# Two rows of a down matrix on one partition in a one-core decoder layer

## The diff under test

The down matrix has 256 rows, one for each hidden unit. Before, rows p and 128 + p lay on partition p, and a load brought two packets of 4 KB to each partition. Now rows 2p and 2p + 1 lie there, and a load brings one packet of 8 KB. Hidden unit 2p + j must then lie on partition p of half j, so ACT's copy of bank 5 reads every second column: for gate and up alike it writes first the even units and then the odd ones. The bytes, the products and their order stay.

```diff
         def load_down(eng, i, e):
-            eng.dma_start(down_w[i], a["w_down"][0, e].rearrange("(j p) n -> p j n", j=2)).then_inc(dn_in[i], 16)
+            eng.dma_start(homes[i][:, 2 * KT * HID:], a["w_down"][0, e].rearrange("(p j) n -> p (j n)", j=2)).then_inc(dn_in[i], 16)
...
-            sp.dma_start(down_spare, a["w_down"][0, EB + 2].rearrange("(j p) n -> p j n", j=2)).then_inc(s["third_down_in"], 16)
+            sp.dma_start(heads[:, KT * HID:], a["w_down"][0, EB + 2].rearrange("(p j) n -> p (j n)", j=2)).then_inc(s["third_down_in"], 16)
...
-                        sp.dma_start(down_w[r], a["w_down"][0].rearrange("e (j p) n -> p (e j) n", j=2)[:, bass.ds(2 * e, 2), :]).then_inc(dn_in[r], 16)
+                        sp.dma_start(homes[r][:, 2 * KT * HID:],
+                                     a["w_down"][0].rearrange("e (p j) n -> p e (j n)", j=2)[:, bass.ds(e, 1), :]).then_inc(dn_in[r], 16)
...
-                    act.copy(u_sb, B[5][:, :]).then_inc(s["u_ready"], 1)
+                    act.copy(u_sb.rearrange("p (g j n) -> p g j n", g=2, j=2),
+                             B[5][:, :].rearrange("p (g n j) -> p g j n", g=2, j=2)).then_inc(s["u_ready"], 1)
```

## The program it belongs to

```python
def one_block(args):
    toks, eid = args
    xb = h[toks]
    a = xb @ w_gate[eid]          # 1024 x 256
    u = xb @ w_up[eid]            # 1024 x 256
    return (jax.nn.silu(a) * u) @ w_down[eid]     # 256 x 1024
```

## The kernel as it stood

| | before |
|---|---|
| median of 3 runs | 366.81 us (366.29 to 368.23) |
| profiled execution, its own time | 366.42 us |
| span of the profile | 364.4 us |
| PE busy | 335.3 us (92%) |
| ACT busy | 108.9 us (30%) |
| DMA packets and bytes | 26681, 117.37 MB |
| packets under 2 KB, under 8 KB | 6176, 18464 |
| chain that ended last, by engine | PE 67%, DMA 19%, DVE 6%, ACT 3% |

### Profiler output for the unedited kernel

The page is one execution under the profiler, slowest core; times in us unless marked ns, Lnnn a source line. Parts: engine busy times, 40 slices in busy tenths (PEclk is TensorE's granted clock), DMA queues, the critical chain, the costliest instruction groups (busy, mean ns, idle before and its releaser), DMA issues.

```text
span 364.4 us, 6134 instructions
## 1 busy us (share of the span) xinstructions
PE 335.3 (92%) x2256; PEld 191.8 (53%) x2256; DVE 146.6 (40%) x436; ACT 108.9 (30%) x291; POOL 61.7 (17%) x117
## 2 busy tenths in 40 slices
PE   8999999598999999999999999999896797598794
PEld 8544455356654446856556574565452363263552
DVE  3002756856843456326525234352251161135213
ACT  4006255445732026033132231413111221122210
POOL 0061956355773000000000000400000000000000
PEclk9999999989999998999999999999898799989998
DMA  8899500008961999579999999999999999999913
GB/s 302 323 416 417 208 0 2 1 2 322 383 235 32 420 426 419 202 273 387 417 420 422 421 420 419 418 414 416 416 419 420 416 416 419 418 419 416 411 57 120
DMA packets 26681, 117.37 MB, mean 322 GB/s; under 512 B 5664, under 2 KB 6176, under 8 KB 18464
## 3 DMA queue, kind: packets, MB, share of 16 engines
q1 hardware_dynamic: 26224, 116.81, 79.4%
q10 hardware_dynamic: 432, 0.22, 0.2%
HBM read 115.97 MB, written 1.05 MB: 321 GB/s over the span
## 4 chain that ended last, share of the span: by engine, by line
PE 67%; DMA 19%; DVE 6%; ACT 3%; issue 2%; POOL 2%; SPq 1%; DVEq 0%; ACTq 0%; POOLq 0%
DMA ring<-in_w_up 19%; PE bank L1014 12%; PE bank L881 8%; PE bank L765 7%; PE bank L1041 6%; PE bank L970 5%; PE bank L1024 5%; PE bank L1052 5%; PE bank L772 4%; PE bank L746 3%; PE bank L947 2%; PE bank L796 1%; ACT zone L639 1%; PE bank L939 1%; PE bank L802 1%
## 5 line engine op out<-in xcount | busy, mean ns | idle before, releaser
L1014 PE MATMUL bank<-ring,x_sb 128*32 128x512 f32 x432 | 56.9, 648 | 12.9 <-DMA ring<-in_w_up 12.9
L1422 DVE COPY zone<-bank 32x256 f32<-32x256 f32 x64 | 26.7, 417 | 72.8 <-PE bank L1041 72.3
L715 ACT COPY zone<-bank 128x512 f32<-128x512 f32 x32 | 18.7, 585 | 78.0 <-PE bank L1014 76.3
L1024 PEld LDWEIGHTS bank<-const,zone 128*128 128x128 f32 x256 | 31.6, 191 | 14.3 <-ACT zone L715 9.8
L1024 PE MATMUL bank<-const,zone 128*128 128x32 f32 x256 | 33.0, 273 | 2.1 <-ACT zone L715 2.1
L706 ACT COPY zone<-bank 32x256 f32<-32x256 f32 x64 | 23.3, 364 | 32.7 <-PE bank L1041 32.3
L970 PE MATMUL bank<-zone,actT 128*128 128x128 f32 x256 | 32.3, 280 | 0.0
L1041 PE MATMUL bank<-ring,zone 128*32 128x256 f32 x432 | 30.2, 399 | 1.7 <-DVE zone L1415 1.7
L970 PEld LDWEIGHTS bank<-zone,actT 128*128 128x128 f32 x256 | 29.8, 192 | 3.1 <-issue 2.2
L772 PE MATMUL bank<-ring,actT 128*128 128x512 f32 x64 | 29.9, 614 | 0.0
L1014 PEld LDWEIGHTS bank<-ring,x_sb 128*32 128x32 f32 x432 | 12.3, 113 | 33.2 <-issue 17.1
(11 more groups left out here) (211 smaller groups left out, 390.5 us busy)
## 6 DMA issues: line engine op xcount, KB each, us to landing
ring<-in_w_gate SPq DMA_DIRECT2D x27, 1024.0 KB, 17.6
ring<-in_w_up SPq DMA_DIRECT2D x27, 1024.0 KB, 20.0
ring<-in_w_down SPq DMA_DIRECT2D x27, 1024.0 KB, 17.8
ring<-in_w_in SPq DMA_DIRECT2D x8, 512.0 KB, 11.2
ring<-in_w_out SPq DMA_DIRECT2D x2, 2048.0 KB, 19.7
ring<-in_w_in SPq DMA_DIRECT2D x8, 464.0 KB, 8.4
zone<-in_w_gate SPq DMA_DIRECT2D x2, 1024.0 KB, 10.5
zone<-in_w_up SPq DMA_DIRECT2D x2, 1024.0 KB, 13.2
```

The source lines that it names most:

```text
L715: act.copy(u_sb, B[5][:, :]).then_inc(s["u_ready"], 1)
L1014: ins = pe_.matmul(B[5][C * j:C * j + C, :].rearrange("p (g n) -> p g n", g=2), xg[:, k, C * i:C * i + C], weights[:, k, :, :], start=(k < ...
L1024: ins = pe_.matmul(B[6][:, C * c:C * c + C], u_sb[:, P * c:P * c + P], const[:, CS:CS + C], start=True, stop=True)
L1422: ins = dve.tensor_copy(y_sb[C * i:C * i + C, 256 * q:256 * q + 256], B[7][C * q:C * q + C, 0:256])
```

## On the chip

Change in run time: -0.41%.

| | before | after |
|---|---|---|
| median of 22 runs each | 367.04 us (365.34 to 369.0) | 365.42 us (363.12 to 367.98) |
| ratio, 95% interval | | 0.9959 (0.9939 to 0.9978) |
| profiled execution, its own time | 366.42 us | 366.13 us |
| span of the profile | 364.4 us | 364.2 us |
| DMA packets | 26681 | 22585 |

The kernel became 0.4% faster, 1.5 us by the ratio. The forecast had been 366.9 us, with no change as the likeliest outcome. The two profiled executions differ by 0.2 us only, less than the medians do, so where the 1.5 us come from has to be read inside them.

What follows compares the result with a forecast made beforehand. From 240 us on the experts' stretch was taken as bound by the weight loads, not TensorE. The sum was 366.8 us - 0.3 (DMA rate) + 0.4 (ACT's copy) = 366.9 us, range 364.5 to 369.0 us.

Steps and rivals of the forecast that it cites:

- 0.3 us gained at the DMA rate: Over the 160 us before 317 us: gain in rate put at 0, within 0.5%, 0 to 0.8 us; summed as -0.3 us.
- What bounds the stretch: Experts from 240 us on: bound by the weight loads, not TensorE; transfers at a share of 1.02 and 418 GB/s.
- A 4 KB packet is carried as fast as an 8 KB one: Down loads: about 4 KB packets at 30 us moved 423 GB/s, against 418 GB/s for the mixture, so no rate gain.
- The way to the faster side: Down matrices' third of 160 us: 8 KB packets save 2%, 1.1 us and more, ending near 364.5 us; faster 0.22.
- ACT's strided copy: Last four experts: ACT's copy, 0.59 us each, reads PSUM at stride two; 0.1 us more per copy, 0.4 us in all.
- The tail: Last four experts: paced by TensorE and the engines between its products; last gate-up product at 349.34 us, transfer share 0.15.

## Looking back

### Why the forecast of no change was wrong

The forecast was 366.9 us, a net +0.1 us on 366.8 us: 0.3 us gained at the DMA rate (a value inside its bounds of 0 to 0.8 us, without a reason of its own) and 0.4 us lost on ACT. The measured ratio is 0.9959 (0.9939 to 0.9978), 1.5 us less. With the two terms as the runs show them, 1.3 us gained and nothing lost, the sum would have been 365.5 us; 365.42 us were measured. (The 366.8 us were the median of 3 runs; 22 runs of the kernel before, beside the changed one, gave 367.04 us.)

**What bounds the stretch: right.** The weight loads set the time of the experts from 240 us on. The loads in fact kept the DMA engines full from about 174 us, at a share of 101.4% before and 101.0% after, and the gain accrues over all of it.

**"A 4 KB packet is carried as fast as an 8 KB one": wrong, and this is the step that failed.** It was read from one stretch, 30 to 34 us, at 423 GB/s with packets of about 4 KB, set against 418 GB/s of the mixture in the experts' part (one third of the bytes in packets of 4 KB, two thirds in packets of 8 KB). The stretches on either side of it in the same trace, before the change, say something else:

```profile
25.00:30.00 5.00, 5.00 (x14) 2.47 (x13) 0.00 (x0) 0.00 (x0) 0.00 (x0) 1.00 1.03 408
30.00:34.00 4.00, 4.00 (x11) 1.90 (x10) 0.00 (x0) 3.16 (x14) 0.00 (x0) 1.00 1.03 423
34.00:38.00 4.00, 4.00 (x10) 1.71 (x9) 3.39 (x7) 2.96 (x8) 2.79 (x4) 1.00 1.02 414
```

The last two columns are the engines' share and GB/s. Together the three give (5 x 408 + 4 x 423 + 4 x 414) / 13 = 414 GB/s, below the mixture. So short a stretch can't carry the argument: in the changed kernel's stream, nearly all of it in 8 KB packets at 422 GB/s, pieces of 3.5 us read from 409 to 432 GB/s. The single packets settle it: the median is 159 ns for 4 KB and 309 ns for 8 KB, so two packets of 4 KB take 318 ns, 2.9% more than one of 8 KB. The Trainium skill, page "DMA: Bandwidth & Descriptors", section "Why small descriptors are slow (HBM only)", states a fixed overhead of about 3 cycles for each packet beside the beats of 32 B. This case agrees that there is a fixed cost. Its size here is about 9 ns; by an estimate with that page's beat that is the time of some 8 beats (8192 B are 256 beats in 300 ns, 1.17 ns each), more than the 3 cycles stated there, and the measurement decides. It still shows at 4 KB.

**The main cause.** Each down matrix gives an engine 8 packets fewer, 8 x 9 ns = 0.072 us. Between 174 and 315 us 18.3 down matrices pass through full engines: 1.3 us. The last wait for a load ended at 317.01 us before, and at 315.29 and 315.71 us in two traces of the changed kernel. The start of the stream shifts by some tenths of a us from trace to trace, so the steps are firmer: from one waited load to the one four experts later it took 30.11 and 30.12 us before, and 29.79 to 29.83 us with the change in both traces, 0.3 us less, where 4 x 0.072 = 0.29 us are to be expected. With the rows placed as in the change and ACT's copy as in the change, but two packets of 4 KB instead of one of 8 KB, the ratio was 1.0004 (0.9979 to 1.003) and the steps were 30.08 and 30.13 us: the gain is the number of packets, and no other part of the change brings one that the runs resolve. With four packets of 2 KB the kernel took 2.3 us more than before, ratio 1.0064 (1.0039 to 1.0089), where 0.144 us for each of 19 experts (32 x 84 ns on an engine against 16 x 159 ns) had given 2.7 us; the steps were 30.68 and 30.71 us, as 4 x 0.144 us more than before makes them. With 8 KB packets for experts 9 to 31 alone the ratio was 0.9969 (0.9943 to 0.9995), so the place is the late stream.

**The way to the faster side had been named, and sized at 1.1 us** for 2% on the down matrices. It was this mechanism; the packets show 2.9%. It should have carried the forecast. Its end point was not worked out, though: 366.8 - 1.1 gives 365.7 us and not 364.5 us, and the "more with the rest of the loads" that was to make up the difference can't come from this change, as the gate and up loads had packets of 8 KB already.

**ACT's strided copy, counted at +0.4 us: wrong in size.** It took 586 ns against 585 ns, so the four copies on the path cost nothing. The figure came from a DVE operation with two inputs at a stride of eight, which says nothing of ACT's read at a stride of two; and the two DVE operations that were compared differ in more than the stride, as the slower one (1134 ns) reads one input from PSUM and the faster one (748 ns) both from SBUF.

**The tail.** That the last experts are paced by TensorE and the engines between its products is right, and it explains why a single pair of traces shows less than the medians. In the first trace of the changed kernel the last wait ended 1.7 us earlier and the span was only 0.2 us shorter: 16 products that fill a wait of TensorE, at 345.45 us, took 3.45 us instead of 1.98 us, at a granted clock of 0.62 between 345 and 348 us where it was 1.00 before. In the second it was the gate-up products behind the last wait, 3.64 us at a clock of 0.50 against 2.98 us at 0.62. From the last wait to the end of the span the traces took 47.4 us before, 48.9 and 48.0 us with the change, 48.1 us with two packets of 4 KB, 48.0 us with 8 KB packets for experts 9 to 31 alone, and 48.9 us with four packets of 2 KB. The trace with two packets of 4 KB has the packets of before and no gain, so the longer tail isn't a price of faster loads in that case. With 8 KB packets for experts 9 to 31 alone the last wait ended 1.44 us earlier than before (315.57 us) and the last down products still started 1.44 us earlier (354.82 us against 356.26 us), so the gain can reach the end whole. There is one trace of before, and whether its short tail is chance, or earlier loads make the stretches at the lower clock any likelier, was not tried; the medians, 1.0 to 1.6 us better, leave little room for it.

### What to carry to other kernels

Where the DMA engines are full for a long stretch, count packets per engine and multiply by the fixed cost that the packets' own durations show, here 9 ns: at 4 KB a byte is still 3% dearer than at 8 KB, and a layout that joins two rows on one partition takes it back if the permutation can ride on a copy that is made anyway. The gain is that share of the part of the stream that changes: here a third of the bytes, over some 141 of 364 us, so 0.4% of this kernel. Compare rates over long stretches, or take the durations of single packets, before calling two rates equal; a stretch of a few microseconds is no evidence at the level of 1%.

### What the runs showed of the hardware

- A packet's time on its engine is a line through 84, 159 and 309 ns for 2, 4 and 8 KB, with about 9 ns at zero bytes.
- In this copy ACT reads PSUM at a stride of two elements as fast as it does contiguous ones: 586 ns for 128x512 float32 against 585 ns.
- SyncE's issue instruction is longer the more packets the loads ahead of it have: a median of 0.47 us for a gate load before (256 packets to a down matrix), 3.5 us when the down matrices came in 512 packets each, 0.33 us when they came in 128. With full engines this cost no time: at 512 packets four experts took 30.7 us, as the packets' own durations give.
